# The last block of the MLP's down projection as seven products, with the final norm in another order

### What is the reference?

```python
def rms_norm(x, g):
    y = x * lax.rsqrt(jnp.mean(x * x, axis=-1, keepdims=True) + EPS)
    return y * g

    ...
    hf = rms_norm(x, norm_mlp[l])
    x = x + jnp.square(jax.nn.relu(hf @ w_up[l])) @ w_down[l]
    return rms_norm(x, norm_final)
```

### What was edited?

The last block runs as the other fifteen do, by seven products; the quarter `C12`, its split, staging and store are gone. The last two products are P4 (token tiles 2 and 3) and P3 (token tiles 0 and 1). Tiles 2 and 3 are normed behind P4's landing, tiles 0 and 1 behind P3's, and the output is stored in the order 2, 3, 0, 1. The diff, cut to its core:

```diff
-OPERANDS_Q7 = ("P1", "P4", "P2", "P5", "C12", "P6", "P7", "P3")
+LAST = (2, 3, 0, 1)
...
-        for e in range(3):
+        for e in range(4):
             down_block(Block_no(3, 4, N_UP + e))
...
# stores
-        for t in range(NT):
-            sp.wait_ge(out_left, t + 1)
+        for i, t in enumerate(LAST):
+            sp.wait_ge(out_left, i + 1)
             sp.dma_start(out_v[:, t, 0:D // 2], x_half[t // 2][:, t % 2, 0:D // 2]).then_inc(out_stored, 16)
-            sp.wait_ge(out_right, t + 1)
+            sp.wait_ge(out_right, i + 1)
             sp.dma_start(out_v[:, t, D // 2:D], x_half[t // 2][:, t % 2, D // 2:D]).then_inc(out_stored, 16)
...
# ScalarE
         act.wait_ge(pair_free, 7 * (N_WIDE + N_BLOCKS - 1 - N_UP))
         for m in range(NT):
+            last_squares(junk_l[m][:], m, slice(0, D // 2), 0)
+        act.wait_ge(pair_free, 7 * (N_WIDE + N_BLOCKS - 1 - N_UP) + 2)
+        for m in range(2):
+            last_squares(junk_r[m][:, 0:BLK], m, cols(2, BLK), 1)
+        act.wait_ge(pair_free, 7 * (N_WIDE + N_BLOCKS - 1 - N_UP) + 6)
+        for m in (2, 3):
+            last_squares(junk_r[m][:], m, slice(D // 2, D), 1)
+        left_scale(0)
+        left_scale(1)
+        for m in range(2):
+            act.wait_ge(z_landed, m + 1)
+            last_squares(junk_r[m][:, BLK:2 * BLK], m, cols(3, BLK), 2)
+        left_scale(2)
+        left_scale(3)
...
# VectorE
+        left_gain(0)
+        left_gain(1)
+        left_gain(2)
+        left_gain(3)
+        land(last, "P4")
+        norm_sum(2, 7, 2)
+        norm_sum(3, 8, 2)
+        right_scale(0)
+        right_scale(1)
+        for m, bank in enumerate(bank_pair(1, "P3")):
+            if m == 0:
+                dve.wait_ge(z_full, 1)
+            else:
+                dve.wait_ge(unit_used, last.units(UNITS))
+            nc.vector.scalar_tensor_tensor(out=tile_cols(m, 3), in0=bank[:], scalar=m_inv[:, m:m + 1],
+                                           in1=tile_cols(m, 3), op0=ALU.mult, op1=ALU.add).then_inc(z_landed, 1)
+        norm_sum(0, 9, 3)
+        norm_sum(1, 10, 3)
+        right_scale(2)
+        right_scale(3)
...
# TensorE: first bank of the last unit tells VectorE on its own
+                if m == 0 and n == UNITS - 1 and isinstance(b.turn, int) and b.of(1) == N_BLOCKS - 1:
+                    ins.then_inc(z_full, 1)
...
-        for m in range(NT):
-            for z in range(4):
-                if m == 0:
-                    pe.wait_ge(unit_lo, last.units(4 + z + 1))
-                ins = plain_step(m, z // 2, 4 + z, 4 + 2 * (z % 2))
-                if z % 2:
-                    ins.then_inc(z_full, 1)
```

More of the change, by code:

```diff
@@ L79 @@
 OPERANDS = ("P1", "P4", "P2", "P5", "P6", "P7", "P3")
-OPERANDS_Q7 = ("P1", "P4", "P2", "P5", "C12", "P6", "P7", "P3")
-OPERAND_POS = {"P1": 4, "P4": 4, "P2": 5, "P5": 8, "C12": 9, "P6": 10, "P7": 11, "P3": 12}
+LAST = (2, 3, 0, 1)
+OPERAND_POS = {"P1": 4, "P4": 4, "P2": 5, "P5": 8, "P6": 10, "P7": 11, "P3": 12}
 SUM_POS = {"S1": 6, "S2": 7, "S3": 10, "S4": 11}
@@ L149, in next @@
         return Block_no(self.turn, self.per, self.first + by)
-def operand_list(b):
-    return OPERANDS_Q7 if isinstance(b.turn, int) and b.of(1) >= N_UP - 2 else OPERANDS
 def operands_before(b, name):
-    extra = 1 if isinstance(b.turn, int) and b.of(1) == N_UP - 1 else 0
-    return b.of(7, 8 + extra + operand_list(b).index(name))
+    return b.of(7, 8 + OPERANDS.index(name))
 def operands_until(b, by):
-    return 8 + b.of(7, 1 - 7 * by + 7 if isinstance(b.turn, int) and b.of(1) == N_UP - 1 and by == 1 else 7 - 7 * by)
+    return 8 + b.of(7, 7 - 7 * by)
 def reads(b, name, by=0):
@@ L173, in stage @@
 def stage(b, name):
-    return operand_list(b).index(name) % STAGES
-STAGE_TOTAL = tuple((N_UP - 2) * n + 2 * len(OPERANDS_Q7[i::STAGES]) for i, n in enumerate((3, 2, 2)))
+    return OPERANDS.index(name) % STAGES
+STAGE_TOTAL = tuple(N_UP * len(OPERANDS[i::STAGES]) for i in range(STAGES))
 def stage_before(b, name):
[L183 to L186, removed]
+    i = OPERANDS.index(name)
+    return b.of((3, 2, 2)[i % STAGES], i // STAGES)
 def uses_before(blk, m):
@@ L359, in hybrid_layer @@
     c11 = (c11_0, c11_1)
-    operand_tile = {"P4": c22, "P2": c21, "C12": c12, "P5": s1, "P6": s2, "P7": c12, "P3": c21}
+    operand_tile = {"P4": c22, "P2": c21, "P5": s1, "P6": s2, "P7": c12, "P3": c21}
     x_half = [at("x_half0", S + 2 * KB, [P, 2, D]), at("x_half1", R + 16 * KB, [P, 2, D])]
@@ L366, in hybrid_layer @@
     sides = [{n: at(f"side_{n}_{i}", SIDE_AT[i][n], [P, 2, 4, 256], F32R) for n in PRODUCTS} for i in range(2)]
-    side_c12 = at("side_c12", A + 32 * KB, [P, 2, 4, 256], F32R)
     gain_f = at("gain_f", A, [P, D])
     junk_l = [at(f"junk_l{m}", A + (8 + 4 * m) * KB, [P, D // 2]) for m in range(NT)]
-    junk_r = [at(f"junk_r{i}", (A + (40 + 2 * i) * KB) if i < 4 else R + 2 * (i - 4) * KB, [P, BLK]) for i in range(2 * NT)]
+    junk_r = [at(f"junk_r{i}", (A + (40 + 4 * i) * KB) if i < 2 else R + 4 * (i - 2) * KB, [P, 2 * BLK]) for i in range(4)]
     sum_place = [at(f"sum_place{i}", (R, R + 8 * KB, R2 + 16 * KB, R + 16 * KB)[i], [P, 2, 4, 256], F32R) for i in range(4)]
@@ L388, in hybrid_layer @@
     sums_dram = nc.dram_tensor("sums_scratch", [2, 4, P, 2, 4, 256], F32).ap()
-    hid_dram = nc.dram_tensor("hid_scratch", [8, 8, P, 2, 2, BLK], F32).ap()
+    hid_dram = nc.dram_tensor("hid_scratch", [8, 7, P, 2, 2, BLK], F32).ap()
     sem = nc.alloc_semaphore
@@ L552, in hybrid_layer @@
     state_values_0, state_values_1 = (Wide_no(2 + i, G_MQK // 4 + 2) for i in range(2))
-    def plain_source(n):
-        return piece_of(2 * (n // 4) + n % 2, n // 2 % 2, True)
     def tile_cols(m, j):
         return x_half[m // 2][:, m % 2, cols(j, BLK)]
-    def z_bank(m, j):
-        return (acc, aux)[j][m]
     x_v = x[0].rearrange("(t p) d -> p t d", p=P)
@@ L820, in _ @@
         sp.dma_start(gain_f[:], norm_final.partition_broadcast(P)).then_inc(fin_loaded, 16)
-        sp.dma_start(side_c12[:].bitcast(F32).rearrange("p h k n -> p (h k n)"),
-                     hid_dram[7, 7].rearrange("p h a n -> p (h a n)")).then_inc(fin_loaded, 16)
         down_block(Block_no(3, 4, N_UP + 2))
-        for t in range(NT):
-            sp.wait_ge(out_left, t + 1)
+        for i, t in enumerate(LAST):
+            sp.wait_ge(out_left, i + 1)
             sp.dma_start(out_v[:, t, 0:D // 2], x_half[t // 2][:, t % 2, 0:D // 2]).then_inc(out_stored, 16)
-            sp.wait_ge(out_right, t + 1)
+            sp.wait_ge(out_right, i + 1)
             sp.dma_start(out_v[:, t, D // 2:D], x_half[t // 2][:, t % 2, D // 2:D]).then_inc(out_stored, 16)
@@ L881, in _ @@
         inv_rms(c_rs[:], c_var[:], c_sum[:], D, c_rs_ok)
-        for t in range(NT):
-            pool.wait_ge(f_stat, t + 1)
+        for i, t in enumerate(LAST):
+            pool.wait_ge(f_stat, i + 1)
             nc.gpsimd.tensor_tensor(f_rs[:, t:t + 1], f_var[:, t:t + 1], half_neg[:, 0:1], ALU.pow).then_inc(f_rs_ok, 1)
@@ L1317, in operand_hi @@
         def operand_hi(b, name):
-            if name in ("P1", "P4", "P2", "C12"):
-                act.wait_ge(hid_ready, b.of(8, 2 * ("P1", "P4", "P2", "C12").index(name) + 2))
+            if name in ("P1", "P4", "P2"):
+                act.wait_ge(hid_ready, b.of(8, 2 * ("P1", "P4", "P2").index(name) + 2))
             else:
@@ L1323, in operand_hi @@
             st = stage(b, name)
-            if not b.opens or operand_list(b).index(name) >= STAGES:
+            if not b.opens or OPERANDS.index(name) >= STAGES:
                 act.wait_ge(stage_stored[st], 16 * SUM_STORES[st] + stage_before(b, name) * 16)
@@ L1328, in store_operand @@
         def store_operand(b, name):
-            i = 7 if name == "C12" else PRODUCTS.index(name)
+            i = PRODUCTS.index(name)
             dst = hid_dram[ds(b.turn * (b.per // 2) + b.first // 2, 1), i, :, :, b.first % 2, :].rearrange("q p h n -> p (q h) n")
@@ L1335, in operands_at @@
         def operands_at(b, n):
-            for name in operand_list(b):
+            for name in OPERANDS:
                 if OPERAND_POS[name] == n - 1:
@@ L1387, in _, with last_squares @@
                 down_block(Block_no(r, 4, N_UP + e))
-        for e in range(3):
+        for e in range(4):
             down_block(Block_no(3, 4, N_UP + e))
[L1390 to L1394, removed]
+        def last_squares(junk_, m, part, column):
+            nc.scalar.activation(junk_, x_half[m // 2][:, m % 2, part], ACT.Square,
+                                 accum_out=x_sums[:, m, column:column + 1]).then_inc(x3_sq, 1)
@@ L1396, in _, with left_scale @@
+        def left_scale(i):
+            m = LAST[i]
+            act.wait_ge(left_ready, m + 1)
+            act.wait_ge(f_rs_ok, i + 1)
+            left = x_half[m // 2][:, m % 2, 0:D // 2]
+            nc.scalar.activation(left, left, ACT.Copy, scale=f_rs[:, m:m + 1]).then_inc(out_left, 1)
```

(19 more changed lines are left out.)

### Where does the old version spend its time?

How to read it: one execution, slowest core, us unless ns; L and a number is a source line. 1 busy time by engine, 2 the same in 40 slices (tenths; PEclk the granted TensorE clock), 3 DMA queues, 4 the chain that set the end, 5 groups by cost and what they waited for, 6 DMA issues and landing times.

```text
span 2772.7 us, 36781 instructions
## 1 busy us (share of the span) xinstructions
PE 2729.0 (98%) x13705; PEld 2306.5 (83%) x13705; DVE 1948.3 (70%) x2465; ACT 1198.3 (43%) x1603; POOL 51.3 (2%) x130
## 2 busy tenths in 40 slices
PE   8999999999999999999998999999999999999998
PEld 7888888888788888888877899999998788888887
DVE  6674345454576556632347999999998999999995
ACT  6342234343433223322346566666665433333333
POOL 1000000000000000000000000000000000000000
PEclk9999999999999999999999999999999999999999
DMA  7454223324352223553212565556558954555532
GB/s 275 173 191 142 91 102 106 106 93 149 113 185 97 91 99 99 171 179 106 89 63 91 175 217 177 197 204 226 177 188 323 379 199 190 213 212 227 198 137 106
DMA packets 173367, 454.39 MB, mean 164 GB/s; under 512 B 10729, under 2 KB 10842, under 8 KB 161370
## 3 DMA queue, kind: packets, MB, share of 16 engines
q1 hardware_dynamic: 139608, 375.49, 38.2%
q10 hardware_dynamic: 33666, 77.66, 7.3%
HBM read 367.13 MB, written 85.98 MB: 163 GB/s over the span
## 4 chain that ended last, share of the span: by engine, by line
PE 93%; DVE 4%; DMA 1%; ACT 1%; issue 1%; POOL 0%; ACTq 0%; POOLq 0%; DVEq 0%
PE acc L2230 14%; PE acc L2232 14%; PE acc L2231 14%; PE aux L2629 6%; PE acc L2633 4%; PE acc L2629 4%; PE aux L2662 3%; PE aux L2666 3%; PE aux L2664 3%; PE acc L2666 3%; PE acc L2662 3%; PE acc L2664 3%; PE aux L2633 3%; PE acc L2632 2%; PE acc L2631 2%; PE acc L2338 1%
## 5 line engine op out<-in xcount | busy, mean ns | idle before, releaser
L909 ACT ACTIVATE fhi<-flat 128x1024 fp32r<-128x1024 f32 x388 | 410.1, 1059 | 473.2 <-PE aux L2666 130.9
L1430 DVE TENSOR_TENSOR flo<-flat,fhi 128x1024 fp32r<-128x1024 f32 x388 | 472.1, 1219 | 71.6 <-ACT fhi L909 68.4
L1425 DVE TENSOR_TENSOR wlo<-raw,whi 128x2048 fp32r<-128x2048 f32 x112 | 256.6, 2291 | 318.4 <-ACT whi L897 317.4
L2230 PE MATMUL acc<-act_hi,whi 128*128 128x512 f32 x1088 | 432.7, 398 | 2.1 <-DVE vaug L1557 1.4
L2232 PE MATMUL acc<-act_hi,wlo 128*128 128x512 f32 x1088 | 425.1, 391 | 0.0
L2231 PE MATMUL acc<-act_lo,whi 128*128 128x512 f32 x1088 | 424.1, 390 | 0.0
L897 ACT ACTIVATE whi<-raw 128x2048 fp32r<-128x2048 f32 x112 | 213.8, 1909 | 307.7 <-PE acc L2232 291.4
L2230 PEld LDWEIGHTS acc<-act_hi,whi 128*128 128x128 f32 x1088 | 204.4, 188 | 45.9 <-issue 2.7
L2232 PEld LDWEIGHTS acc<-act_hi,wlo 128*128 128x128 f32 x1088 | 204.2, 188 | 43.9
L2231 PEld LDWEIGHTS acc<-act_lo,whi 128*128 128x128 f32 x1088 | 204.6, 188 | 39.5
L2662 PE MATMUL aux<-fhi,side_P 128*128 128x512 f32 x448 | 175.2, 391 | 3.9 <-DVE x_half L2129 3.9
(11 more groups left out here) (414 smaller groups left out, 5912.9 us busy)
## 6 DMA issues: line engine op xcount, KB each, us to landing
raw<-in_w_in SPq DMA_DIRECT2D x64, 1024.0 KB, 5.0
flat<-in_w_up SPq DMA_DIRECT2D x64, 1024.0 KB, 7.7
flat<-in_w_down SPq DMA_DIRECT2D x64, 1024.0 KB, 5.1
hid_scratch<-staged ACTq DMA_DIRECT2D x114, 512.0 KB, 6.3
side_P<-hid_scratch SPq DMA_DIRECT2D x56, 1024.0 KB, 7.6
flat<-in_w_in SPq DMA_DIRECT2D x16, 1024.0 KB, 5.8
raw<-in_w_out SPq DMA_DIRECT2D x16, 1024.0 KB, 5.1
sum_place<-sums_scratch SPq DMA_DIRECT2D x13, 1024.0 KB, 7.2
```

The costliest lines, as they stand in the source:

```text
L909: nc.scalar.activation(tiles(fhi[ring(b, n)][:], down), unit_source(b, down, n), ACT.Copy).then_inc(unit_hi, 1)
L1425: nc.vector.tensor_tensor(wlo[n % 2][:], raw[n % 4][:], whi[n % 2][:].bitcast(F32), ALU.subtract).then_inc(lo_ready, 1)
L1430: nc.vector.tensor_tensor(tiles(flo[ring(b, n)][:], down), unit_source(b, down, n), tiles(fhi[ring(b, n)][:], down).bitcast(F32), ALU.subt ...
L2230: nc.tensor.matmul(dst, s_hi, v_hi, start=first, stop=False)
```

### What were the times without the change?

| | before |
|---|---|
| time, median of 3 | 2774.79 us (2774.5 to 2774.82) |
| the profiled execution's own time | 2774.69 us |
| its span | 2772.7 us |
| TensorE matmuls busy | 2729.0 us (98%) |
| VectorE busy | 1948.3 us (70%) |
| ScalarE busy | 1198.3 us (43%) |
| granted TensorE clock, mean | 0.997 |

### Faster or slower?

About level: a run takes 0.15% less time than it did.

| | before | after |
|---|---|---|
| time, median | 2776.66 us (2773.86 to 2779.79, 20 runs) | 2771.29 us (2769.78 to 2775.87, 20 runs) |
| ratio after / before | | 0.9985, 95% interval 0.9979 to 0.9991 |
| profiled execution, its own time | 2774.69 us | 2775.87 us |
| its span | 2772.7 us | 2773.9 us |
| last matmul's end (its start + 0.39) | 2763.38 us | 2760.13 us |

The change makes the kernel faster by 0.15%, about 4.2 us by the ratio. Both kernels' times fall into two groups: 10 of before around 2774.6 us and 10 around 2779.4, 14 of after around 2770.9 and 6 around 2775.2 (medians of the groups). Group against group the gain is 3.7 and 4.1 us. The profiled execution of before lies in its lower group and that of after in its upper one, so their spans can't be subtracted; stretches can, where both run alike.

What follows compares the result with a forecast made beforehand. The prediction took TensorE to bound the down projection, running back to back until its last matmul. From 2774.8 us, less 5.4 for matmuls, plus 4.9 for the tail, less 1.0 in the first down block: 2773.3, range 2771.5 to 2776.2.

Steps and rivals of the forecast that it cites:

- TensorE ends 5.44 us earlier: Last block: 192 matmuls become 168, so TensorE's last matmul ends 5.44 us sooner.
- the tail grows by 4.9 us: Behind TensorE's end: late norms and four stores of 0.52 MB falling together take 14.2 us, against 9.3 before.
- 6.4 was said: Tail: first issue of the four stores, 6.4 us behind TensorE's end.
- the prediction took 1.6: Tail: bytes of the stores flow about 1.6 us after their issue.
- 5.2 us of bytes: Tail: four stores of 0.52 MB together take 5.2 us at about 400 GB/s.
- The last scale, put at 7.4 us: Tail: VectorE's last scale is done 7.4 us behind TensorE's end, against 4.1 before.
- 1 us is won in the first down block: First down block: without C12's split and with stages reused later, TensorE's 3.9 us of waits shrink by 1 us.
- The strongest way to the other side: Last block: VectorE's added work holds TensorE up 3.9 us, nothing won in first down block: 2778.2 us; no separate chance.

### Why was the prediction right in its direction and class, and where it was off?

The prediction was 2773.3 us, 1.5 us or 0.05% less than before, and no change beyond 0.2%. Measured are a ratio of 0.9985 (0.9979 to 0.9991) and a median of 2771.29 us, 0.2 us under the low end of the stated range of 2771.5 to 2776.2. Class and direction held. The times of both kernels fall in two groups, 4.4 to 4.8 us apart; compared group with group the gain is 3.7 and 4.1 us, more than twice what was forecast. The times below are of the lower group.

- **The main cause of the gain is the quarter of the hidden activations, C12, that the plain last block needed.** With its split and store put back into the changed kernel, the time rose from 2770.9 to 2773.2 us, and the interval of the ratio to the kernel before, 0.9990 to 1.0008, held 1. The kernel before without C12, with its plain last block, took 2771.0 us against 2774.2 on the same chip. That leaves 0.1 to 1.0 us for the seven products in the last block with their longer tail.
- *Step: TensorE ends 5.44 us earlier, as the last block has 24 matmuls fewer.* It did: from the third down block to the end of the last matmul it is 540.09 us in place of 545.53, 5.44 us less. TensorE has no wait in the new last block, and the twelve down blocks from the third on take 456.96 us in every profile.
- *Step: the tail grows by 4.9 us, from 9.3 to 14.2, set by four stores that fall together.* It grew by 4.4, to 13.7. Kind and size were right, in part by errors that cancel. The first of the last four stores is issued 6.8 us behind TensorE's end where 6.4 was said. Their bytes flow from about 0.8 us behind that issue (an estimate from the rates), where the prediction took 1.6; that was a misreading, as the rates of the kernel before have them flow from about 2768.3, 0.8 us behind the issue at 2767.46. Then 5.2 us of bytes and 0.9 us to the end follow, as said. The last scale, put at 7.4 us, is done at 8.6 (2768.69 less 2760.13), as the landings ahead of it came 0.6 us later than said and the powers on GpSimd stood beside VectorE's scales (one took 1.52 us and the last two 2.28 together, in place of 0.55 each). And the prediction saw four stores together, where all eight stand in one line with a gap of half a microsecond. This line of bytes sets the end: with the late norm chain taken out the tail shrank by 0.6 us only (13.2), and with two of the eight stores taken out by 2.2 us (11.5). Both are single executions, against tails of 13.7 us in both profiles of the changed kernel.
- *Step: 1 us is won in the first down block, off TensorE's 3.9 us of waits for VectorE's landings.* This is the term that was mis-sized: it measured 2.4 us (2773.24 less 2770.89; by the stretch that holds these operands, 163.0 to 163.7 us against 160.9 to 161.2, it is 1.8 to 2.8). The place was right and the row was the wrong one: those waits of TensorE are 3.5 to 4.1 us in the four profiles with C12 or its place and 3.1 to 4.2 in the five without, so they don't show its cost. VectorE does. Behind its wait for the block's first weights it has no slack, and between two of its splits of weights there it takes 11.32 us in every profile without C12 and 13.40 to 13.54 with C12 or its place. The prediction counted VectorE's split of C12, and named the staging buffers in passing. But with that work cut to one column and the store left out, and only the place in the ring of three buffers kept, the kernel stayed at 2772.85 us. An eighth operand turns the ring by one place, so that P6, P7 and P3 wait for younger stores: ScalarE stands 9.7 to 10.7 us for buffers in the first down block in place of 4.9 to 5.7 (0.2 in the kernel before without C12, where the trace puts like waits down to VectorE), and VectorE, which subtracts ScalarE's high part from P6's operand, stands 1.63 us for it. The place costs 1.7 to 2.0 us and the store 0.4 to 0.8.
- *The strongest way to the other side, a last block that holds TensorE up by 3.9 us,* did not come: it showed no wait of TensorE.

The sum with measured terms: -5.4 (matmuls) + 4.4 (tail) - 2.4 (C12) = -3.4 us, against 3.7 and 4.1 measured between like groups. Some 0.3 to 0.7 us are not assigned, and up to 1.5 if the kernel before usually has the shorter tail of 8.4 us that its variant without C12 shows. The traces of the two kernels differ by as much within their first 158 us, where nothing is changed (VectorE's first split of a weight unit starts at 157.85 us in one and at 156.13 in the other).

The Trainium skill, "DMA: Bandwidth & Descriptors", in its Specifications, puts the fabric's ceiling at 435 GB/s; the 403 to 406 GB/s of this tail lie below it and agree with it. By an estimate from that figure alone the output's 4.19 MB would take 9.6 us; the trace has 10.5.

### What carries over to other kernels?

When work is moved out from under the last matmuls, count the bytes that then have nothing to hide under: eight stores of 0.52 MB take 10.5 us in one line at 400 GB/s, and the compute ahead of the last of them cost only the gap of half a microsecond that it left in this line. A faster kind of product in the last block pays for itself only so far as the output was not being stored under the slower one: here 5.4 us were won and 4.4 given back. In a ring of buffers, an item more costs by what it does to the turn of the others: replace its work by one column and keep its place, and its cost shows as what it is. Read such a cost at the engine without slack (here VectorE, 11.32 us against 13.4 to 13.5): the waits of TensorE for VectorE were 3.5 to 4.1 us with it and 3.1 to 4.2 without.

### What did the runs show of the hardware that was not expected?

Two groups of times. The looped up block took 39.36 us in some executions and 39.68 in others, of kernels that are alike there, and kept to it through the loop; 14 times 0.32 us makes the 4.5 us between the groups. The difference is in the matmuls of 128x512. View: timeline of TensorE in the same product, before (lower group), then after (upper group).

```profile
1893.25 0.39 PE L2629 MATMUL aux<-x_top_r,fhi 128*128 128x512 f32 x1
1893.48 0.28 PE L2633 MATMUL aux<-x_top_r,flo 128*128 128x256 f32 x1
1893.59 0.39 PE L2629 MATMUL aux<-x_top_r,fhi 128*128 128x512 f32 x1
```

```profile
1896.00 0.40 PE L2621 MATMUL aux<-x_top_r,fhi 128*128 128x512 f32 x1
1896.24 0.28 PE L2625 MATMUL aux<-x_top_r,flo 128*128 128x256 f32 x1
1896.35 0.40 PE L2621 MATMUL aux<-x_top_r,fhi 128*128 128x512 f32 x1
```

The wide one gives way to the next after 0.230 us on average in the one and 0.237 in the other (80 and 84 of them between 1860 and 2060 us). A block has five such products of 16 wide matmuls each: four are slower in the upper group, by 0.006 to 0.007 us a matmul, and one is quicker, by 0.005 (0.236 to 0.231); together they make the 0.32 us. The granted clock is full in both. What chooses the group stays open. For measuring it means this: with 3 times a kernel, as before had at first (2774.5 to 2774.82), all may lie in one group, and the other group's 2779 is not seen.

A power on GpSimd beside VectorE. The power of one column takes 0.55 us in each of the four rows of the kernel before, where VectorE has no long operation at that moment. After, one starts at 2760.37, 0.16 us behind a scale of VectorE's with two operands in SBUF (2760.21, 1.28 us), and takes 1.52 us; it ends 0.4 us behind that scale. The last power repeats it: it starts about with the scale at 2765.67, and the next scale waits 0.44 us for it until 2767.40. The Trainium skill, "SBUF — State Buffer", section "SBUF: two separate sides", says of the port pair that VectorE and GpSimd share that it is an exclusive lock, held for the whole instruction by whichever began first, also between a VectorE instruction with two inputs in SBUF and a GpSimd one that reads SBUF; the trace agrees. Here it delayed two scales by 0.44 us each ahead of the stores, and the bytes hid most of that.

A stretch at the lower clock that cost 0.2 us at most. View: sums by stretch, first down block, the first profile of the kernel after and then the second.

```profile
2138.30:2183.70 45.40, 42.34 (x188) 34.48 (x187) 40.21 (x46) 22.25 (x29) 0.00 (x0) 0.96 1.03 407
```

```profile
2137.10:2182.30 45.20, 40.95 (x188) 33.30 (x187) 40.23 (x46) 22.18 (x29) 0.00 (x0) 1.00 1.02 408
```

In the first the mean granted clock is 0.96, with a stretch at the lower level (1.2 GHz) behind a wait of TensorE of 2.8 us (from 2159 to 2162 us the mean is 0.63); in the second it is full. The block takes 45.4 and 45.2 us. VectorE fills it in both: it is busy for 40.2 us, the third figure, and waits 5.0 and 4.7 us in one piece for a unit whose weights are still being loaded, with the DMA engines full at 407 GB/s. TensorE has the time to spare.
